# Sixteen gate tiles ahead of time instead of eighteen, and eight merged pairs instead of seven

## The chip, the cores and the metric

One core of a Trainium2 chip runs the whole kernel in one launch. The metric is the device time in microseconds (us), the median of several runs. TensorE is called PE here, VectorE DVE, ScalarE ACT, GpSimd POOL and SyncE SP; SP issues the DMAs.

## The reference, cut to what matters

The reference runs a block of attention and of a long convolution, and then a second block on 1024 tokens of width 1024. All is float32. The change touches the second block's mixer:

```python
xn = rmsnorm(h, norm_mix_w)
proj = xn @ w_in                     # many parts; mg has 4 * 1024 columns
ya = hgrn2_branch(...); yb = ssd_branch(...); yc = gla_branch(...); yd = rglru_branch(...)
branch_out = einsum('blnw,nwd->blnd', stack(ya, yb, yc, yd), w_branch)
gates = sigmoid(mg).reshape(b, l, 4, 1024)
merged = sum(gates * branch_out, axis=2)
h = h + merged @ w_out
```

`mg` is the gates' product. In tiles of 128 channels by 1024 tokens it has 32 *gate tiles*, numbered 4 * channel tile + branch, and `branch_out` has 32 *branch tiles* of the same size. `hgrn2_branch` (4 heads) and `gla_branch` (4 heads, handled two at a time) are gated linear attention: `score[j, i]` in blocks of 128 tokens is built level by level, from neighbours outwards.

## The kernel before, in words

Every engine has its own list of instructions, written out in order, with waits on semaphores between the lists. Nothing is scheduled at run time.

**Dense jobs.** A product of a 128-channel weight tile with `xn` is a *job* of the class `Dense`. The jobs stand in one list, in the order of the `add` calls in `Mixer.__init__`. SP loads their weights into 4 slots in that order (`mixer_sp`), PE multiplies them in that order (`multiply(pe, segs)`), ACT moves the result from PSUM to SBUF in that order (`evict(act, segs)`). A job has two *segments* of 512 tokens; one segment is 8 matmuls of 128x512, which the profile shows as 16 records on line 122, since a float32 matmul has two.

**Fillings.** The mixer's stages (`gated_pe`, `ssd_pe`, `lru_pe`) put segments of the job list between their own small matmuls. In the gated stage, `fills(g)` says how many segments follow each step of tile g: "v" (turning the values), levels 0 to 7, "k", "u", "o" and "end". Tiles 0 to 3 are the four hgrn2 heads, tiles 4 and 5 hold two gla heads each (`H = 2`).

**A level of a gated tile.** Level n is 8 small products a head into PSUM (`gated_pe`, line 2514). DVE multiplies each head's result with a mask (`mask`, lines 2678 for level 0 and 2682 after it), adds it to the score (`accumulate`, line 2691), and makes the exponents (lines 2644, 2645) and factors (lines 2663, 2664) of later levels; ACT takes the exponentials (line 2564). There are two PSUM buffers. A tile of one head uses them in turn, one a level; a tile of two heads uses both in every level:

```python
if u >= 2:
    pe.wait_ge(M.masked, u + H - 2)       # u counts head-levels; H heads in this tile
for c in range(LT):
    for h in range(H):
        mm = pe.matmul(ps[:, (u + h) % 2, queries], left[t.rows[h], at], right[t.rows[h], queries], ...)
M.dense.multiply(pe, fill.get(n, 0))
```

So in tiles 4 and 5 the matmuls of level n + 1 wait until DVE has masked both heads of level n.

**Where the gate tiles are made.** `SPILLED` gate tiles are ordinary jobs among the fillings. Each goes from PSUM into one of three ring buffers (`into_ring`, `gate`), SP stores it to DRAM (`spill`) and brings it back in the merge (`bring_back`), where ACT takes the sigmoid. A ring buffer can be written again when its former content is freed; the ring's uses are numbered in the order of the `into_ring` calls. The rest of the gate tiles is made in the merge, two at a time: `GATE_PAIRS` pairs, each a 2x2 block product of two weight tiles with `xn`'s halves in seven block products instead of eight (`product_pe`, line 3464; 4 matmuls each). DVE makes sums of the weights (`pair_weights_dve`) and of the products (`gate_pair_dve`), ACT takes two sigmoids. The halves of `xn` are combined once (`gate_turn_dve`).

**The merge.** `merge_pe` first runs the branch jobs of the spilled tiles, then for each pair its seven products and its two branch jobs (two segments of 4 matmuls each):

```python
for i in range(GATE_PAIRS):
    for name in PRODUCTS:
        product_pe(pe, M, name, i)
    dense.multiplied += SEG * 2
    dense.multiply(pe, SEG * 2)
```

DVE multiplies each branch result with its gate (line 3285) and adds up (line 3292).

Of tiles 4 and 5 the list of fillings is, before: the rest of tile 5's inputs (gq1, gk1, gv2, gv3), gate6, gate7, gg0, gg1, gate8 to gate10, gg2, gg3: 13 jobs, 26 segments, 13 a tile.

Of the kernel before, what the change touches and what calls it, by code (L numbers as in the profile page):

```python
# [80 lines left out]
class Dense:  # L81
# [10 lines left out]
    def add(self, name, *args, **kw):  # L92
        self.at[name] = len(self.jobs)
        self.order.append(sum(1 for job in self.jobs if job.last))
        self.jobs.append(Job(*args, **kw))
# [2039 lines left out]
KEY = 128  # L2135
LEVELS = 7
SH = 8
SPILLED = 18
FT = 22
PLAIN = 2  # L2140
GATE_PAIRS = (4 * DT - SPILLED) // 2
OUT_PAIRS = DT // 2
# [30 lines left out]
class Mixer:  # L2173


    def __init__(self, ph, mem, A, K, shared):
# [93 lines left out]
        def into_ring(name, w, func, after=None):  # L2270
            n = len(self.ring_use)
            self.ring_use[name] = n
            if after is None and n >= 3:
                after = (self.freed[n % 3], 16 * (n // 3))
            add(name, w, xn, self.ring[:, n % 3], func, after=after)

        def gate(n):
            into_ring(f"gate{n}", A["w_gates"][n], ACT.Copy)
# [22 lines left out]
        def last_inputs(m):  # L2301
            add(f"gq{m}", w["gq"][m], xn, tiles[4 + m].q, scale=64 ** -0.5, after=(self.factored, 16 * (3 + m)))
            add(f"gk{m}", w["gk"][m], xn, tiles[4 + m].k, after=(self.factored, 16 * (3 + m)))
            turned = (self.ab_filled, use["v", 3 + m, m] + 1)
            for h in range(2):
                add(f"gv{2 * m + h}", w["gv"][2 * m + h], xn, tiles[4 + m].raws[h], after=turned)
# [3 lines left out]
        low_gate(1)  # L2310
        into_ring("hg3", w["hg"][3], ACT.Copy)
        last_inputs(1)
        gate(6)
        gate(7)
        into_ring("gg0", w["gg"][0], ACT.Copy)
        into_ring("gg1", w["gg"][1], ACT.Copy)
        for n in range(8, 11):
            gate(n)
        into_ring("gg2", w["gg"][2], ACT.Copy)
        into_ring("gg3", w["gg"][3], ACT.Copy)  # L2320
# [4 lines left out]
            into_ring(f"lg{t}", w["lg"][t], ACT.Gelu_apprx_tanh)  # L2325
        for t in range(4):
            into_ring(f"z{t}", w["sz"][t], ACT.Silu)
        for n in range(11, SPILLED):
            gate(n)
        for n in range(4 * DT):  # L2330
            if n < SPILLED:
                self.ring_use[f"back{n}"] = len(self.ring_use)
# [7 lines left out]
        for n in range(FT):  # L2340
            add(f"g{n}", w_in[n][:, 0:DT], xn, self.ring[:, n % 3], ACT.Silu, after=(self.ffn_norm.rooted, self.ffn_norm.parts + 2),
                each=(self.ffn_norm.normed, self.ffn_norm.tiles) if n == 0 else None, last=n < PLAIN)
            add(f"u{n}", w_in[n][:, DT:2 * DT], xn, last=n < PLAIN)
        self.spills = [f"gate{n}" for n in range(11)]
        self.spills += [f"{kind}{t}" for t in range(4) for kind in ("lx", "lg")]
        self.spills += [f"gate{n}" for n in range(11, SPILLED)]

    def next_inputs(self, h, w):

# [19 lines left out]
def fills(g):  # L2369

    if g < 3:
        return {"v": 1, 1: 1, 2: 1, 3: 1, 4: 1, 5: 1, 6: 1, 7: 2, "k": 1, "u": 1, "o": 1}
    if g == 3:
        return {"v": 2, 0: 2, 1: 1, 2: 1, 3: 1, 4: 1, 5: 1, 6: 1, 7: 2, "k": 2, "u": 1, "o": 1}
    return {"v": 1, 0: 1, 1: 1, 2: 1, 3: 1, 4: 1, 5: 1, 6: 1, 7: g - 3, "k": 1, "u": 1, "o": 1, "end": 5 - g}


def prefetch_sp(sp, Y, M):
# [10 lines left out]
def mixer_sp(sp, M, x_in):  # L2389
    A, dense, Z = M.A, M.dense, M.shared  # L2390
    lag = dense.slots + 1
    spilled_at = {dense.at[name] + lag: name for name in M.spills}
    back_at = {dense.at[f"branch{n - 3}"] + lag: n for n in range(3, SPILLED)}
    for i in range(dense.slots, len(dense.jobs)):
# [5 lines left out]
        if i in back_at:  # L2400
            bring_back(sp, M, back_at[i])
        if i == dense.at[f"gate{SPILLED - 1}"] + lag:
            for n in range(3):
# [57 lines left out]
def bring_back(sp, M, n):  # L2461

    use = M.ring_use[f"back{n}"]
    M.await_free(sp, f"gate{n}")
    if n < 3:
        sp.wait_ge(M.freed[use % 3], 16 * (use // 3))
    else:
        sp.wait_ge(M.dense.emptied[1], M.dense.evicted_at(f"branch{n - 3}"))
    sp.dma_start(M.ring[:, use % 3], M.A["spill"][M.spills.index(f"gate{n}")]).then_inc(M.ring_in[use % 3], 16)
# [13 lines left out]
def gated_pe(pe, M, g):  # L2483
    t, ps, ab, before, ident = M.tiles[g], M.ps, M.ab, M.before[g], M.ident
    H, fill = t.H, fills(g)
    for h in range(H):
        if M.use["v", g, h]:
# [69 lines left out]

def gated_act(act, M, g):
    t, before, fill = M.tiles[g], M.before[g], fills(g)
    evict = M.dense.evict  # L2560
    def decays(n):
# [1579 lines left out]
```

## Time and profile before

| | |
|---|---|
| three runs | 4558.88, 4559.82, 4560.01 us; median 4559.82 |
| profiled execution | 4557.41 us, its span 4555.6 us |
| PE busy | 4445.8 us, 98% of the span |
| DVE, ACT, POOL busy | 47%, 22%, 1% |
| mean granted clock of PE | 0.99 of full speed |
| gated tiles 4 and 5 | from about 2506 to 2762 us |
| the merge's pairs of gate tiles | 3355 to 3619 us |

A row of the timeline gives the start, the time from the first record's start to the last one's end, the engine, the line, the operation, the tiles and shapes, the number of records and, in brackets, the idle time before it with what ended it. Matmuls are pipelined, so the end of a row lies a little behind the start of the next; differences of starts are used.

### The profile page before, as it was taken

What the parts mean: (1) busy time and instruction counts of PE and PEld (TensorE: products, weight loads), DVE (VectorE), ACT (ScalarE), POOL (GpSimd) and SP (SyncE); (2) the same over time, 40 slices, a digit from 0 to 9 for tenths busy, and PEclk for the clock granted to TensorE, in tenths of its full rate; (3) what the DMA queues carried; (4) which work ended last, traced back from release to release, by engine and by line L of the source; (5) the groups of instructions that cost most, each with busy time, mean ns of one, the idle gap of its engine ahead of it and who ended that gap; (6) DMA issues with size and microseconds to landing.
All of it is one profiled execution on the core that took longest, in us unless ns stands there. A gap on an engine that the chain in (4) does not pass through costs nothing.

```text
span 4555.6 us, 39229 instructions
## 1 busy us (share of the span) xinstructions
PE 4445.8 (98%) x16324; PEld 2215.3 (49%) x16324; DVE 2143.9 (47%) x2537; ACT 1014.0 (22%) x1357; POOL 52.7 (1%) x43
## 2 busy tenths in 40 slices
PE   7999999999999999999999999999999999999998
PEld 3446666543444444445555554444444444444444
DVE  4555555324455788834444454226533453333412
ACT  3135555212222100013333223223200010000000
POOL 0000000001000000000000000000000000000000
PEclk9999999999999999999999999999999999999999
DMA  6200000221233322221101111112321221111211
GB/s 260 76 28 11 6 11 11 104 74 42 97 105 126 129 88 88 106 84 42 46 33 33 33 47 37 42 50 82 105 66 44 83 79 37 46 46 43 79 47 54
DMA packets 111389, 298.77 MB, mean 66 GB/s; under 512 B 25798, under 2 KB 43974, under 8 KB 106475
## 3 DMA queue, kind: packets, MB, share of 16 engines
q1 hardware_dynamic: 94284, 284.72, 17.7%
q10 hardware_dynamic: 16928, 11.54, 0.8%
q8 instruction: 130, 2.13, 0.2%
q14 instruction: 47, 0.38, 0.0%
HBM read 236.92 MB, written 59.31 MB: 65 GB/s over the span
## 4 chain that ended last, share of the span: by engine, by line
PE 65%; DVE 9%; issue 1%; ACT 1%; POOL 0%; DMA 0%; DVEq 0%; SPq 0%; POOLq 0%
PE late_dense L122 31%; PE late_four L3464 11%; PE late_two L3464 5%; PE late_four L3694 3%; PE late_four L1453 2%; PE late_four L2514 2%; PE late_dense L3694 2%; PE late_two L3694 1%; PE late_four L1699 1%; PE late_four L1434 1%; PE late_two L1647 1%; PE late_two L2868 0%; PE late_two L2870 0%; PE late_two L2540 0%; DVE arena L2031 0%
## 5 line engine op out<-in xcount | busy, mean ns | idle before, releaser
L122 PE MATMUL late_dense<-arena 128*128 128x512 f32 x3944 | 1737.8, 597 | 7.8 <-ACT arena L1805 4.1
L122 PEld LDWEIGHTS late_dense<-arena 128*128 128x128 f32 x3944 | 746.0, 191 | 919.8 <-issue 907.7
L3464 PE MATMUL late_four<-arena 128*128 128x512 f32 x1160 | 504.5, 592 | 0.0
L135 ACT ACTIVATE arena<-late_dense 128x512 f32<-128x512 f32 x198 | 118.0, 597 | 1067.3 <-PE late_dense L122 1039.3
L3464 PEld LDWEIGHTS late_four<-arena 128*128 128x128 f32 x1160 | 220.4, 190 | 277.4 <-issue 273.8
L122 PE MATMUL attn_dense<-arena 128*128 128x512 f32 x640 | 281.3, 597 | 4.1 <-ACT arena L637 2.1
L3464 PE MATMUL late_two<-arena 128*128 128x512 f32 x576 | 253.4, 592 | 0.0
L3513 DVE TENSOR_TENSOR arena<-late_four,arena 128x512 f32<-128x512 f32 x145 | 98.8, 690 | 299.2 <-PE late_four L3464 295.0
L839 PE MATMUL attn_dense<-matrices,arena 128*128 128x128 f32 x1280 | 187.5, 282 | 18.2 <-ACT arena L885 16.1
L122 PEld LDWEIGHTS attn_dense<-arena 128*128 128x128 f32 x640 | 121.0, 191 | 158.6 <-issue 153.2
L3464 PEld LDWEIGHTS late_two<-arena 128*128 128x128 f32 x576 | 109.4, 190 | 137.8 <-issue 136.3
L839 PEld LDWEIGHTS attn_dense<-matrices,arena 128*128 128x128 f32 x1280 | 135.3, 141 | 72.2 <-issue 32.1
L915 DVE TENSOR_REDUCE arena<-attn_aux 128x1 f32<-128x1280 f32 x64 | 95.5, 1492 | 145.0 <-PE attn_far L819 90.2
L885 ACT ACTIVATE arena<-attn_dense 128x512 f32<-128x512 f32 x192 | 107.8, 596 | 242.1 <-PE attn_dense L839 233.7
L808 PE MATMUL attn_aux<-arena 64*128 64x512 f32 (+1 forms) x384 | 155.8, 539 | 1.6 <-ACT arena L770 0.8
L808 PE MATMUL attn_far<-arena 64*128 64x512 f32 (+1 forms) x384 | 155.9, 539 | 0.0
L852 PE MATMUL attn_dense<-arena 128*64 128x128 f32 x2560 | 153.9, 275 | 0.8 <-DVE arena L922 0.8
L852 PEld LDWEIGHTS attn_dense<-arena 128*64 128x64 f32 x2560 | 138.4, 137 | 11.6 <-ACT arena L885 10.6
L3694 PE MATMUL late_four<-arena 128*128 128x512 f32 x320 | 139.0, 592 | 0.0
L3513 DVE TENSOR_TENSOR arena<-late_two,arena 128x512 f32<-128x512 f32 x72 | 49.4, 691 | 154.3 <-PE late_two L3464 152.3
L1434 PE MATMUL late_four<-arena 128*128 128x512 f32 x256 | 113.2, 595 | 6.6 <-DVE arena L1469 6.6
L3531 ACT ACTIVATE arena<-arena 128x512 f32<-128x512 f32 x40 | 25.2, 630 | 402.0 <-DVE arena L3513 402.0
(408 smaller groups left out, 4778.1 us busy)
## 6 DMA issues: line engine op xcount, KB each, us to landing
arena<-in_ada_w SPq DMA_DIRECT2D x12, 2048.0 KB, 7.8
arena<-in_w_ffn_in SPq DMA_DIRECT2D x44, 512.0 KB, 4.1
arena<-in_hy_w_in SPq DMA_DIRECT2D x32, 512.0 KB, 3.4
spectrum<-arena SPq DMA_DIRECT2D x8, 2048.0 KB, 8.1
arena<-spectrum SPq DMA_DIRECT2D x8, 2048.0 KB, 11.6
arena<-in_w_gates SPq DMA_DIRECT2D x32, 512.0 KB, 3.3
spill<-arena SPq DMA_DIRECT2D x26, 512.0 KB, 4.5
arena<-spill SPq DMA_DIRECT2D x26, 512.0 KB, 4.4
```

The lines of the kernel that those rows point to most:

```text
L122: mm = pe.matmul(self.ps[:, n % SEG], self.wbuf[:, slot, k], job.rhs[:, k, cols], start=(job.first and k == 0), stop=(job.last and k == kt ...
L135: act.activation(job.out[:, cols], self.ps[:, n % SEG], job.func, scale=job.scale, bias=job.bias).then_inc(self.emptied[n % SEG], 1)
L808: mm = pe.matmul(Y.scores[e][:, lo:hi], Y.Q[rows, p, tokens], keys, start=True, stop=(p < 4))
L839: tr = pe.transpose(bank[:, n * P:(n + 1) * P], Y.probs[:, s % 2, e, k * P:(k + 1) * P], Y.ident)
L852: mm = pe.matmul(bank[64 * e:64 * e + 64, 0:P], v, Y.turned[:, s % 2, 4 * (k // 2) + 2 * e + k % 2], start=(k == 0), stop=(k == NT - 1))
L885: act.activation(dst, src, ACT.Copy).then_inc(sem, 1)
L915: dve.reduce_max(Y.top[:, at:at + 1], Y.scores[e][:, 0:N], AX_X).then_inc(Y.topped, 1)
L1434: mm = pe.matmul(Y.group[:, 2 * a + part], Y.pair_tables[f][:, LT * part + r + 4 * k], rhs[:, r + 4 * k], start=(k == 0), stop=(k == 1))
L1453: mm = pe.matmul(Y.group[:, bank], filter_block(Y, kind, r, sign), rhs[:, r], start=(at == 0), stop=(at == 1))
L3464: mm = pe.matmul(product_bank(M, name, i), left[:, k], right[:, k], start=(k == 0), stop=(k == 3))
L3513: dve.tensor_tensor(out, product_bank(M, product, i), other, ALU.add).then_inc(M.summed_up, 1)
L3694: mm = pe.matmul(bank, left[:, k], right[:, k], start=(first and k == 0), stop=(last and k == count - 1), skip_group_check=True)
```

## The change

`SPILLED` goes from 18 to 16, so `GATE_PAIRS` from 7 to 8: gate tiles 16 and 17 are no longer jobs among the fillings but the first pair of the merge. Between tile 5's inputs and the ssd stage there are three gate jobs (6 to 8) in place of five (6 to 10); the list for tiles 4 and 5 is now gq1, gk1, gv2, gv3, gg0, gg1, gate6, gate7, gate8, gg2, gg3: 11 jobs. The seven gate jobs after `z3` are renumbered. `fills(g)` of tiles 4 and 5 has no filling at levels 0 and 2 any more. The list of stored tiles follows.

```diff
-SPILLED = 18
+SPILLED = 16
...
         last_inputs(1)
-        gate(6)
-        gate(7)
         into_ring("gg0", w["gg"][0], ACT.Copy)
         into_ring("gg1", w["gg"][1], ACT.Copy)
-        for n in range(8, 11):
+        for n in range(6, 9):
             gate(n)
...
-        for n in range(11, SPILLED):
+        for n in range(9, SPILLED):
             gate(n)
...
-        self.spills = [f"gate{n}" for n in range(11)]
+        self.spills = [f"gate{n}" for n in range(9)]
         self.spills += [f"{kind}{t}" for t in range(4) for kind in ("lx", "lg")]
-        self.spills += [f"gate{n}" for n in range(11, SPILLED)]
+        self.spills += [f"gate{n}" for n in range(9, SPILLED)]
...
-    return {"v": 1, 0: 1, 1: 1, 2: 1, 3: 1, 4: 1, 5: 1, 6: 1, 7: g - 3, "k": 1, "u": 1, "o": 1, "end": 5 - g}
+    return {"v": 1, 1: 1, 3: 1, 4: 1, 5: 1, 6: 1, 7: g - 3, "k": 1, "u": 1, "o": 1, "end": 5 - g}
```

## Rows read from the trace of the kernel before

**Rows 1.** The page: busy time of PE, and its granted clock in 40 slices.

```profile
PE 4445.8 (98%) x16324; PEld 2215.3 (49%) x16324; DVE 2143.9 (47%) x2537; ACT 1014.0 (22%) x1357; POOL 52.7 (1%) x43
...
PEclk9999999999999999999999999999999999999999
```

**Rows 2.** Windows: length, then busy us of PE, PEld, DVE, ACT, POOL; granted clock; DMA.

```profile
2599.00:2727.00 128.00, 125.75 (x578) 67.28 (x573) 62.79 (x76) 30.00 (x36) 0.00 (x0) 1.00 0.15 50
...
3355.00:3619.00 264.00, 264.00 (x616) 116.85 (x615) 86.53 (x133) 18.96 (x21) 0.00 (x0) 1.00 0.17 59
```

**Rows 3.** Timeline of PE, tile 4: levels 0, 1, 3 (L2514), fillings behind 0 to 2.

```profile
2514.78 2.06 PE L2514 MATMUL late_four<-arena 64*128 64x128 f32 x32
2516.77 7.13 PE L122 MATMUL late_dense<-arena 128*128 128x512 f32 x16
2523.84 2.00 PE L2514 MATMUL late_four<-arena 64*128 64x64 f32 x32
2525.77 7.13 PE L122 MATMUL late_dense<-arena 128*128 128x512 f32 x16
...
2534.76 7.13 PE L122 MATMUL late_dense<-arena 128*128 128x512 f32 x16
2541.83 2.00 PE L2514 MATMUL late_four<-arena 64*128 64x64 f32 x32
```

**Rows 4.** Timeline of PE, tile 5: filling of level 0, level 1, and level 6.

```profile
2643.76 7.13 PE L122 MATMUL late_dense<-arena 128*128 128x512 f32 x16
2650.82 2.00 PE L2514 MATMUL late_four<-arena 64*128 64x64 f32 x32
...
2701.82 2.00 PE L2514 MATMUL late_four<-arena 64*128 64x64 f32 x32 [0.93 <-DVE arena L2682]
```

**Rows 5.** Timeline of DVE, tile 4's levels 0 to 2, then tile 5's level 5.

```profile
2516.87 2.36 DVE L2678 TENSOR_TENSOR arena<-late_four,arena 128x1024 f32<-128x1024 f32 x2 [6.33 <-PE late_four L2514]
...
2520.95 0.69 DVE L2664 TENSOR_TENSOR arena<-arena 128x512 f32<-128x512 f32 x1
...
2534.86 1.29 DVE L2682 TENSOR_TENSOR arena<-late_four,arena 128x512 f32<-128x512 f32 x2 [4.10 <-PE late_four L2514]
...
2700.39 1.28 DVE L2682 TENSOR_TENSOR arena<-late_four,arena 128x512 f32<-128x512 f32 x2
```

**Rows 6.** Timeline of PE in the merge: 17 branch tiles, then pair 0.

```profile
3238.38 116.97 PE L122 MATMUL late_dense<-arena 128*128 128x512 f32 x272 [2.51 <-DVE arena L3285]
3355.19 13.90 PE L3464 MATMUL late_four<-arena 128*128 128x512 f32 x32
...
3379.22 13.90 PE L122 MATMUL late_dense<-arena 128*128 128x512 f32 x32
3392.95 10.46 PE L3464 MATMUL late_four<-arena 128*128 128x512 f32 x24
```

**Rows 7.** Timeline of PE in the long convolution, and windows of 1 us there.

```profile
1914.70 2.02 PE L1647 MATMUL late_two<-arena 128*128 128x128 f32 x16 [0.83 <-DVE arena L2071]
1919.23 14.38 PE L1647 MATMUL late_two<-arena 128*128 128x128 f32 x112 [2.51 <-DVE arena L2074]
...
1920.00:1921.00 1.00, 1.00 (x8) 1.00 (x7) 0.08 (x1) 0.00 (x0) 0.00 (x0) 0.53 0.06 16
1921.00:1922.00 1.00, 1.00 (x6) 1.00 (x6) 0.00 (x0) 0.00 (x0) 0.00 (x0) 0.50 0.00 0
1922.00:1923.00 1.00, 1.00 (x7) 1.00 (x6) 0.73 (x1) 0.00 (x0) 0.00 (x0) 0.50 0.00 0
1923.00:1924.00 1.00, 1.00 (x9) 1.00 (x8) 0.36 (x1) 0.00 (x0) 0.00 (x0) 0.77 0.00 0
```

**Rows 8.** Tile 4's one idle row of PE, and windows behind two idle times.

```profile
2590.49 1.06 PE L2523 MATMUL late_two<-matrices,arena 128*128 128x128 f32 x8 [1.90 <-DVE arena L2717]
...
2591.00:2595.00 4.00, 4.00 (x15) 2.09 (x13) 3.97 (x10) 1.02 (x1) 0.00 (x0) 1.00 0.00 0
...
3239.00:3242.00 3.00, 3.00 (x9) 1.33 (x8) 0.00 (x0) 0.99 (x1) 0.00 (x0) 1.00 0.52 176
```

## The prediction

> **What bounds the kernel now.** I read the page's busy times and granted clock first, then the windows of the two stages that the change touches, then the timelines of PE and DVE there. PE is busy for 98% of the span at the full clock level, 2.4 GHz [rows 1], so every PE instruction counts unless it fills time in which PE would wait anyway. In tile 5's stretch PE is busy for 125.75 of 128 us and DVE for 62.79, in the merge's pairs PE for all of 264 us and DVE for 86.53 [rows 2]. In these averages PE is the bound of both stages, and DVE could take more. The reader is to see in the timeline what the average hides. Level matmuls and fillings alternate without a gap [rows 3], but while a filling of 7 us runs, DVE does the masking that the next level waits for [rows 5]. The filling is work and cover at once.
>
> **What is removed.** Tiles 4 and 5 lose the segment behind level 0 and the one behind level 2, four in all. From the filling's start to the next level's start is 2523.84 - 2516.77 = 7.07 us at level 0 and 2541.83 - 2534.76 = 7.07 at level 2 [rows 3]; tile 5 has the same pitch at level 0, 7.06 [rows 4], and again at its level 2. 4 x 7.07 = 28.28 us.
>
> **What appears at level 0.** With two heads both PSUM buffers are in use at each level, so level 1's matmuls wait for both masks of level 0. These start at 2516.87, 0.10 behind the matmuls, and take 2.36, to 2519.23 [rows 5]. From the end of a mask to PE's start I take 0.15: tile 5's masks end at 2700.39 + 1.28 = 2701.67 and PE, which waited for them, starts at 2701.82 [rows 4, 5]. So level 1 starts at 2519.38, and PE waits 2519.38 - 2516.77 = 2.61 us.
>
> **What appears at level 2.** Its masks are half as wide: 0.10 behind the matmuls and 1.29 long [rows 5], plus 0.15: 1.54 us of waiting. DVE has to be free at that time, so I follow it on. In the new order level 1's matmuls run from 2519.38 for 1.93 us (2525.77 - 2523.84 [rows 3]), to 2521.31. DVE is done with the factors for level 2 at 2520.95 + 0.69 = 2521.64 [rows 5] and starts level 1's masks then, 0.3 us late; masks, two sums, two exponents and two factors are eight operations. The four behind level 0's masks end 2521.64 - 2519.23 = 2.41 us after them, 0.60 each, so eight take 4.8, to about 2526.5. Level 1's filling still covers them: it ends at 2521.31 + 7.07 = 2528.38. So DVE is idle when level 2's matmuls end, and the 1.54 stand. ACT's exponentials are a level ahead and are not what ends the wait. Level 3 keeps its filling, in which DVE catches up before the norm of the tile before. Queued behind PE's new waits are only the level matmuls and the next filling; ACT and SP wait for that filling's result with 7 us in hand.
>
> Both tiles: 2 x (2.61 + 1.54) = 8.30 us. The gated stage gets shorter by 28.28 - 8.30 = 19.98 us, not by 28.28.
>
> **What is added in the merge.** A pair's seven products take 3379.22 - 3355.19 = 24.03 us of PE, and its two branch tiles 3392.95 - 3379.22 = 13.73 [rows 6]. The branch tiles are done in either kernel (the 17 plain ones in 116.97 us are 6.88 each [rows 6]), so the pair costs 24.03. PE has no idle time there [rows 2], so all of it is on the path. DVE gets seven product sums and four weight sums, ACT one copy and two half-tile sigmoids; DVE has 264 - 86.53 us free over seven pairs, 25 us a pair, which covers eleven operations of some 0.7. Were that cover gone, they would cost 7.6 us. Weight sums and loads of the new first pair come where those of the old one came, two branch tiles earlier.
>
> **What is moved, and costed at nothing.** gq1 to gv3 are done one to four steps later, still before tile 5 begins. gg0 and gg1 come earlier, well before their sigmoid at tile 5's level 3. gate6 takes the ring buffer of the last hgrn2 gate, freed in tile 4's level 5; gate7 and gate8 wait for the buffers of gg0 and gg1 at tile 5's levels 4 and 6, as gate9 and gate10 do now. SP's order of loads, stores and returns around them is the same, with two stores and two returns fewer, and ACT has four evictions and two sigmoids fewer. PE hides all of this. If one of these waits did reach PE, it would cost at most the part of a filling, under 7 us. The later pairs' products take PSUM banks one place on, with the same distance of six between uses.
>
> Without the clock the sum is 24.03 - 19.98 = +4.05 us.
>
> **The clock.** No row shows level matmuls of two heads with more than 0.93 us of idle time between them [rows 4], so I bound this cost from rows. In the long convolution PE did 2.02 us of narrow matmuls and waited 2.51; less than 1 us after it started again, the granted clock fell from 2.4 to 1.2 GHz, and over four windows of 1 us it lost 0.47 + 0.50 + 0.50 + 0.23 = 1.70 us of full-speed work [rows 7]. Against this, an idle time of 2.51 between full 128x512 matmuls in the merge, and one of 1.90 at tile 4's end, were followed by the full clock [rows 6, 8]. So one new gap costs between 0 and 1.70 us, and four between 0 and 6.8. The new gaps have narrow matmuls on both sides: 64x128 and 64x64 at level 0, 64x64 twice at level 2. That is nearest to the row in which the clock fell, so I take three falls in four gaps, 5.10 us.
>
> The Trainium skill's "TensorE: Matmul & The Clock Gate" (section "A second HAM failure mode: psum-queue depth-cycling") says that a kernel in which PE idled briefly and often between groups of matmuls, while cycling through PSUM banks, had its clock swing between the two levels and lost throughput. By that rule all four gaps fall and the sum is +10.9; the trace agrees at 1920 us and disagrees at 3239 [rows 7, 8].
>
> **Sum.** +4.05 + 5.10 = +9.15 us on the profiled execution's 4557.41 us, 4566.6. The median of the runs lies 2.41 above that execution; on it, 4559.82 + 9.15 = 4569.0. About 0.2% is what a measurement of this kernel can tell from no change; that is 9.12 us, so the forecast lies on that line.
>
> **Rivals.**
> - *Waits, but the clock holds.* None or one of the gaps brings a fall: +4.05 to +5.75, 4563.9 to 4565.6. For it: rows 8, and that the gaps of level 2 are shorter than 1.90. Against it: the narrow work on both sides. It decides if the granted clock in tiles 4 and 5 stays at 1.00. This lies on the "no change" side.
> - *The change pays.* PE doesn't wait at levels 1 and 3 because the masks are ready in time: 24.03 - 28.28 = -4.25, 4555.6. For it: DVE is busy for half of the stage only [rows 2]. Against it: the wait's condition needs both heads' masks, and these can't begin before the matmuls end. It decides at the first start of level 1. Even this is less than 0.2%: no case that I can price reaches faster by more.
> - *DVE falls behind.* In tile 5 PE already waits 0.93 us for masks at level 6 [rows 4]. If the shorter levels 0 to 3 push DVE's norm work back, the waits at levels 4 to 7 grow, to as much as one level's eight operations, 4.8 us, in each tile: 4.05 + 9.6 = +13.65 with no fall, 4573.5. For it: the 0.93. Against it: the filling of level 3 stays, and DVE is idle before it. It decides if PE waits more than 0.93 us at a level behind the third.
>
> **How the numbers follow.** Two to four falls: 0.70 (7.45, 9.15 or 10.85 us; 0.20, 0.28 and 0.22 of the whole). Clock holds: 0.18. The change pays: 0.05. DVE behind: 0.07. The time is that of three falls, 4569.0. Slower by over 0.2% are four falls, half of three falls and nearly all of DVE behind: 0.22 + 0.14 + 0.07 = 0.43. Faster by over 0.2%: 0.02, for what I don't see. The rest, 0.55, is within 0.2%. The range from 4562.5 to 4572.5 takes in the clock rival with some 1.4 us for the runs' spread below it, and all falls with 1.8 above; it leaves out the change that pays and most of DVE behind.
>
> **What would show it.** In tiles 4 and 5 of the changed profile: an idle time of about 2.6 us before the matmuls of level 1 and 1.5 before level 3, put down to DVE's mask lines; four gaps in all. The stretch from level 0 to level 3 shrinks from 2541.83 - 2514.78 = 27.05 us to about 17.1 (plus up to 1.7 for a fall). The granted clock is below 1.00 in tiles 4 and 5, by 5 us of full-speed work in all. In the merge there are eight pairs of 37.76 us, with no idle time of PE, and 15 plain branch tiles before them. Wrong would be gaps of another length, no fall or one, or PE idle in the merge.

## The result and the profile after

| | before | after |
|---|---|---|
| median of 13 runs | 4559.28 us (4555.73 to 4561.71) | 4568.52 us (4564.73 to 4570.67) |
| profiled execution, its span | 4557.41, 4555.6 | 4569.41, 4567.6 |

The ratio is 1.002, 95% interval 1.0012 to 1.0028: 9.24 us slower, 5.5 to 12.8 by the interval (0.0012 and 0.0028 of 4559.28). The forecast was +9.15.

The page after, to be read against [rows 1]: PE is busy for 5.9 us more, and the mean granted clock of the profiled execution goes from 0.990 to 0.988. Neither says where the time went.

```profile
PE 4451.7 (97%) x16316; PEld 2218.6 (49%) x16316; DVE 2150.5 (47%) x2548; ACT 1012.4 (22%) x1354; POOL 52.7 (1%) x43
```

The two edits therefore have to be read in their stages. The timeline of PE in tile 4, from level 0 (L2512 is the old L2514), against [rows 3]:

```profile
2519.41 2.06 PE L2512 MATMUL late_four<-arena 64*128 64x128 f32 x32
2523.99 2.21 PE L2512 MATMUL late_four<-arena 64*128 64x64 f32 x32 [2.53 <-DVE arena L2676]
2526.14 8.56 PE L122 MATMUL late_dense<-arena 128*128 128x512 f32 x16
2534.63 2.00 PE L2512 MATMUL late_four<-arena 64*128 64x64 f32 x32
2538.10 2.63 PE L2512 MATMUL late_four<-arena 64*128 64x64 f32 x32 [1.47 <-DVE arena L2680]
2540.66 9.83 PE L122 MATMUL late_dense<-arena 128*128 128x512 f32 x16
2550.32 1.88 PE L2552 MATMUL late_two<-arena,matrices 128*128 128x512 f32 x4
```

and the same place in tile 5:

```profile
2641.37 2.06 PE L2512 MATMUL late_four<-arena 64*128 64x128 f32 x32
2645.96 2.00 PE L2512 MATMUL late_four<-arena 64*128 64x64 f32 x32 [2.53 <-DVE arena L2676]
2647.89 7.13 PE L122 MATMUL late_dense<-arena 128*128 128x512 f32 x16
2654.96 2.00 PE L2512 MATMUL late_four<-arena 64*128 64x64 f32 x32
2658.42 3.40 PE L2512 MATMUL late_four<-arena 64*128 64x64 f32 x32 [1.47 <-DVE arena L2680]
2661.76 9.02 PE L122 MATMUL late_dense<-arena 128*128 128x512 f32 x16
2670.61 1.88 PE L2552 MATMUL late_two<-arena,matrices 128*128 128x512 f32 x4
```

Two things are to be seen. First, level 1 and level 3 each begin behind an idle time that DVE's mask ends. By differences of starts, less the 1.99 us (level 0) or 1.93 us (the others) that a level's matmuls take undisturbed, the waits are 2.59, 1.54, 2.60 and 1.53 us: 8.26 together. Second, behind three of these four gaps the same work takes longer. In tile 4, level 1's matmuls take 2.15 us in place of 1.93 and the filling behind them 8.49 in place of 7.07; at tile 5's level 1 nothing takes longer. The windows there tell why (length, busy us of PE, PEld, DVE, ACT, POOL, then granted clock, DMA):

```profile
2523.00:2530.00 7.00, 6.01 (x38) 3.89 (x39) 7.00 (x12) 1.06 (x1) 0.00 (x0) 0.76 0.00 0
...
2538.00:2547.00 9.00, 8.90 (x41) 5.24 (x42) 5.96 (x10) 1.06 (x1) 0.00 (x0) 0.62 0.00 0
2641.00:2652.00 11.00, 8.47 (x79) 5.92 (x77) 8.54 (x13) 3.23 (x4) 0.00 (x0) 1.00 0.16 49
...
2658.00:2666.00 8.00, 7.58 (x38) 5.18 (x39) 6.29 (x11) 1.06 (x1) 0.00 (x0) 0.57 0.00 0
```

The granted clock was at its lower level, 1.2 GHz, for part of the first, second and fourth window and full in the third. By starts this cost (2.15 - 1.93) + (8.49 - 7.07) = 1.64 us at tile 4's level 0, (2.56 - 1.93) + (9.66 - 6.97) = 3.32 at its level 2 and (3.34 - 1.93) + (8.85 - 6.97) = 3.29 at tile 5's level 2: 8.25 us. Here 6.97 is what the filling behind level 3 took in the kernel before:

```profile
2543.76 7.13 PE L122 MATMUL late_dense<-arena 128*128 128x512 f32 x16
2550.73 1.45 PE L2554 MATMUL late_two<-arena,matrices 128*128 128x512 f32 x3
```

By the windows the dearer falls are longer, not deeper: (1 - 0.76) x 7.00 = 1.7 us of full-speed time are lost in the first and (1 - 0.62) x 9.00 = 3.4 in the second, so the lower level lasted twice as long there.

The merge, against [rows 6]: the plain branch tiles, pair 0's products, its branch tiles, then pair 1; behind it the window of all eight pairs.

```profile
3227.82 103.24 PE L122 MATMUL late_dense<-arena 128*128 128x512 f32 x240 [0.73 <-DVE arena L3283]
3330.89 13.90 PE L3462 MATMUL late_four<-arena 128*128 128x512 f32 x32
...
3354.93 13.90 PE L122 MATMUL late_dense<-arena 128*128 128x512 f32 x32
3368.66 10.46 PE L3462 MATMUL late_four<-arena 128*128 128x512 f32 x24
...
3392.69 13.90 PE L122 MATMUL late_dense<-arena 128*128 128x512 f32 x32
```

```profile
3330.00:3633.00 303.00, 303.00 (x707) 134.14 (x706) 98.28 (x150) 21.68 (x24) 0.00 (x0) 1.00 0.16 57
```

A pair has a pitch of 3392.69 - 3354.93 = 37.76 us, its products 3354.93 - 3330.89 = 24.04, PE is never idle and the clock is full; 240 records for 272 are two plain branch tiles fewer.

**The two profiled executions, piece by piece** (12.0 us apart):

| stretch | after less before |
|---|---|
| up to tile 4's first step (2506.08 before, 2510.70 after), 3.8 of it more lost to the clock | +4.62 |
| tiles 4 and 5 by starts (-28.27 fillings, +8.26 waits and +8.25 clock add up to it within 0.03) | -11.73 |
| tile 5's end to the first pair: two plain branch tiles fewer (-13.76), 1.7 less lost to the clock in the ssd stage, 1.78 less waiting as the merge opens (2.51 [rows 6], now 0.73) | -17.2 |
| one more pair with its branch tiles | +37.76 |
| the rest, 1.3 less lost to the clock | -1.5 |

What is lost to the clock here is PE's busy time x (1 - granted clock), summed over windows of 2 us. What the change does in the stages that it touches is -11.73 + 24.04 = +12.3 us in this pair of executions. The other pieces add up to -0.3. They come from stretches whose matmuls the diff leaves as they were, and one by one they are not small: a change of 9 us can't be read off two spans. Whether the 1.78 us as the merge opens are the change's is open (last section).

### The profile page after: what moved, and what is told of

Same layout as the page of the kernel before. It is cut to its first block, busy times and chain, and to the rows that moved or that the text cites. A ratio compares the mean times of both kernels' runs of the same rounds, so it can differ in the third digit from the quotient of the medians.

```text
span 4567.6 us, 39219 instructions
## 1 busy us (share of the span) xinstructions
PE 4451.7 (97%) x16316; PEld 2218.6 (49%) x16316; DVE 2150.5 (47%) x2548; ACT 1012.4 (22%) x1354; POOL 52.7 (1%) x43
## 4 chain that ended last, share of the span: by engine, by line
PE 65%; DVE 9%; issue 1%; ACT 1%; POOL 0%; DMA 0%; DVEq 0%; SPq 0%; POOLq 0%
PE late_dense L122 31%; PE late_four L3462 11%; PE late_two L3462 5%; PE late_four L3692 3%; PE late_four L1453 2%; PE late_four L2512 2%; PE late_dense L3692 2%; PE late_two L3692 1%; PE late_four L1699 1%; PE late_four L1434 1%; PE late_two L1647 1%; PE late_two L2866 0%; PE late_two L2868 0%; PE late_two L2538 0%; DVE arena L2031 0%
## 5 line engine op out<-in xcount | busy, mean ns | idle before, releaser
L122 PE MATMUL late_dense<-arena 128*128 128x512 f32 x3880 | 1715.6, 599 | 6.0 <-ACT arena L1805 4.1
L122 PEld LDWEIGHTS late_dense<-arena 128*128 128x128 f32 x3880 | 736.4, 192 | 907.8 <-issue 896.1
L3462 PE MATMUL late_four<-arena 128*128 128x512 f32 x1200 | 522.0, 592 | 0.0
L852 PEld LDWEIGHTS attn_dense<-arena 128*64 128x64 f32 x2560 | 138.4, 137 | 11.6 <-ACT arena L885 10.6
L3692 PE MATMUL late_four<-arena 128*128 128x512 f32 x320 | 139.0, 592 | 0.0
L1434 PE MATMUL late_four<-arena 128*128 128x512 f32 x256 | 113.2, 595 | 6.6 <-DVE arena L1469 6.6
```

Source lines behind the costliest of these rows:

```text
L122: mm = pe.matmul(self.ps[:, n % SEG], self.wbuf[:, slot, k], job.rhs[:, k, cols], start=(job.first and k == 0), stop=(job.last and k == kt ...
L852: mm = pe.matmul(bank[64 * e:64 * e + 64, 0:P], v, Y.turned[:, s % 2, 4 * (k // 2) + 2 * e + k % 2], start=(k == 0), stop=(k == NT - 1))
L1434: mm = pe.matmul(Y.group[:, 2 * a + part], Y.pair_tables[f][:, LT * part + r + 4 * k], rhs[:, r + 4 * k], start=(k == 0), stop=(k == 1))
L3462: mm = pe.matmul(product_bank(M, name, i), left[:, k], right[:, k], start=(k == 0), stop=(k == 3))
L3692: mm = pe.matmul(bank, left[:, k], right[:, k], start=(first and k == 0), stop=(last and k == count - 1), skip_group_check=True)
```

## The experiments

Each run stood beside runs of the kernel before on the same chip; differences are against these.

**The fillings moved, no eighth pair.** Eighteen gate tiles and seven pairs as before; the four segments of levels 0 and 2 stand behind the end of their tile. No work is added or left out.

```diff
-    return {"v": 1, 0: 1, 1: 1, 2: 1, 3: 1, 4: 1, 5: 1, 6: 1, 7: g - 3, "k": 1, "u": 1, "o": 1, "end": 5 - g}
+    return {"v": 1, 1: 1, 3: 1, 4: 1, 5: 1, 6: 1, 7: g - 3, "k": 1, "u": 1, "o": 1, "end": 7 - g}
```

> The kernel before, with the fillings of levels 0 and 2 of tiles 4 and 5 taken out and two more segments at each tile's end; 18 gate tiles stay spilled and there is no eighth pair. The work is that of before, so only the waits and the clock can change the time. Theory (waits and clock): the four gaps of 2.6 and 1.5 us appear, 8.3 us, and falls of the clock worth 4 to 8 us, so 12 to 16 us slower than before, 4571 to 4576. Rival (the clock is not a cost of these gaps): 8.3 us slower, about 4567.5. Rival (the loss lies in the merge, the gated stage loses nothing): within 2 us of before.

Measured: 4576.23 us against 4559.34, ratio 1.0036 (1.0022 to 1.005), +16.9. PE's waits in tiles 4 and 5 (us in total, times, longest), and windows around the four gaps:

```profile
PE late_four L2514 <- DVE arena L2678: 5.1, 2, 2.5
PE late_four L2514 <- DVE arena L2682: 3.9, 3, 1.5
```

```profile
2500.00:2530.00 30.00, 27.46 (x150) 16.82 (x149) 10.42 (x16) 8.72 (x10) 0.00 (x0) 0.94 0.06 19
2530.00:2560.00 30.00, 28.53 (x142) 15.43 (x140) 16.12 (x26) 10.22 (x10) 0.00 (x0) 0.89 0.06 18
2640.00:2670.00 30.00, 27.47 (x130) 14.63 (x130) 10.87 (x16) 6.26 (x8) 0.00 (x0) 0.94 0.16 53
2670.00:2700.00 30.00, 27.22 (x169) 15.33 (x168) 19.48 (x23) 12.76 (x13) 0.00 (x0) 0.94 0.05 18
```

These are the waits of the kernel after to the digit (the third on L2682 is the old 0.93). The clock is under 1.00 in all four windows, one for each gap: here all four gaps brought a fall, tile 5's level 0 too, which kept the full clock in the kernel after. By differences of starts they cost 1.63, 3.33, 1.69 and 1.70 us, 8.35 together. The measured 16.9 - 8.3 leaves 8.6 for the clock. The expected range ended at 16, 0.9 too low: its upper end for the clock, 8 us, was too small. So the price of the unfilled levels is the waits and about as much again, and it has nothing to do with the merge.

**The eighth pair alone.** The kernel after with the fillings of before at all levels; two gate tiles that nobody reads (`spare0`, `spare1`) are made there, and stored, as extra work.

```diff
+        for n in range(2):
+            into_ring(f"spare{n}", A["w_gates"][n], ACT.Copy)
...
+        self.spills += ["spare0", "spare1"]
...
-    return {"v": 1, 1: 1, 3: 1, 4: 1, 5: 1, 6: 1, 7: g - 3, "k": 1, "u": 1, "o": 1, "end": 5 - g}
+    return {"v": 1, 0: 1, 1: 1, 2: 1, 3: 1, 4: 1, 5: 1, 6: 1, 7: g - 3, "k": 1, "u": 1, "o": 1, "end": 5 - g}
...
```

> The changed kernel with all fillings of before: the two gate tiles taken out are replaced by two spare products with weights of gate tiles 0 and 1, which are stored and never used. So the pair is added and nothing is saved. Theory: 24.0 us slower than before, 4583.3, no idle time of PE in tiles 4 and 5 at levels 1 and 3 and the clock at 1.00 there. Rival (the pair also costs something outside its own products, by DVE or by loads): more than 26 us slower. Rival (part of the pair is covered): less than 22.

Measured: 4581.69 against 4559.34, ratio 1.005 (1.0037 to 1.0063), +22.4. The window over tiles 4 and 5:

```profile
2500.00:2730.00 230.00, 225.86 (x1064) 120.80 (x1063) 114.41 (x146) 62.39 (x71) 0.00 (x0) 1.00 0.12 40
```

With the fillings back the clock is full, and the only wait for masks is the old 0.93 us. The pair costs its 24.03 within what this measurement can tell. Against it the kernel after is 13.2 us faster; its fillings gave 28.28, its waits took 8.26, so 28.28 - 8.26 - 13.2 = 6.8 are left for the clock, by a difference of medians (the interval of this run alone is 12 us wide).

**The gaps bridged.** The kernel after; behind levels 0 and 2 of tiles 4 and 5 PE does two and one full-width matmuls whose result nobody reads, while it would wait anyway.

```diff
+        if H == 2 and n in (0, 2):
...
+            for _ in range(2 if n == 0 else 1):
+                pe.matmul(d.ps[:, bank], ident, M.xn[:, 0, 0:BANK], start=True, stop=True)
```

> The changed kernel with idle work of PE in the gaps: two matmuls of 128x512 (1.72 us) behind level 0 and one (0.86 us) behind level 2 of tiles 4 and 5, into the PSUM bank that the next filling overwrites; their results are not used. They are shorter than the gaps, so the waits stay. Theory (the clock falls because PE is idle or nearly so there): the clock stays at 1.00 in tiles 4 and 5 and the time is that of the waits alone, 4 us over before, 5 us under the changed kernel, about 4563.5. Rival (the falls don't cost anything that counts): the time of the changed kernel, 4568.5. Rival (added PE work delays the levels): slower than the changed kernel by up to 5 us.

Measured: 4561.83 against 4559.34, ratio 1.0009 (1.0 to 1.0017). That is 6.7 us less than the kernel after by the medians (the two intervals, 1.0 to 1.0017 and 1.0012 to 1.0028, just overlap), with six idle-time matmuls more. The timeline of tile 4 and the window over both tiles:

```profile
2514.62 2.06 PE L2512 MATMUL late_four<-arena 64*128 64x128 f32 x32
2516.60 1.98 PE L2521 MATMUL late_dense<-arena,matrices 128*128 128x512 f32 x4
2519.21 2.00 PE L2512 MATMUL late_four<-arena 64*128 64x64 f32 x32 [0.62 <-DVE arena L2682]
2521.14 7.13 PE L122 MATMUL late_dense<-arena 128*128 128x512 f32 x16
2528.20 2.00 PE L2512 MATMUL late_four<-arena 64*128 64x64 f32 x32
2530.14 1.12 PE L2521 MATMUL late_dense<-arena,matrices 128*128 128x512 f32 x2
2531.67 2.00 PE L2512 MATMUL late_four<-arena 64*128 64x64 f32 x32 [0.41 <-DVE arena L2686]
```

```profile
2500.00:2730.00 230.00, 223.80 (x1091) 121.39 (x1090) 117.14 (x154) 62.55 (x70) 0.00 (x0) 1.00 0.10 33
```

Level 1 starts 2519.21 - 2514.62 = 4.59 us behind level 0, as in the kernel after (4.58), and level 3 starts 3.47 behind level 2 in both: the waits for DVE are untouched. Only the clock differs, and the filling is back at 7.06. The clock is thus a cost of its own, and here useless matmuls in a wait paid for themselves. They shorten the idle time (to 0.62 and 0.41 us) and put full-width work next to it at once; which of the two kept the clock up isn't shown.

**Fillings taken from one-head tiles.** An eighth pair too (against the kernel before), but the four segments come from level 2 of tiles 0 to 3, whose levels use the PSUM buffers in turn; tiles 4 and 5 are filled as before. The order of the gate jobs follows.

```diff
-        return {"v": 1, 1: 1, 2: 1, 3: 1, 4: 1, 5: 1, 6: 1, 7: 2, "k": 1, "u": 1, "o": 1}
+        return {"v": 1, 1: 1, 3: 1, 4: 1, 5: 1, 6: 1, 7: 2, "k": 1, "u": 1, "o": 1}
...
-        return {"v": 2, 0: 2, 1: 1, 2: 1, 3: 1, 4: 1, 5: 1, 6: 1, 7: 2, "k": 2, "u": 1, "o": 1}
+        return {"v": 2, 0: 2, 1: 1, 3: 1, 4: 1, 5: 1, 6: 1, 7: 2, "k": 2, "u": 1, "o": 1}
```

> The eighth pair of the changed kernel, but the four segments are taken from level 2 of the one-head tiles 0 to 3, where the two PSUM buffers alternate between levels; tiles 4 and 5 have the fillings of before. Theory (the waits come from two heads using both buffers): no wait at level 3 of tiles 0 to 3, no fall there, and the time is 24.0 - 4 x 6.95 = 3.8 us under before, about 4555.5. Rival (any level without filling makes PE wait for DVE's masks): four gaps of about 1 us and some falls, 0 to 6 us over before.

Measured: 4554.07 against 4559.34, ratio 0.999 (0.9981 to 0.9998), -5.3. PE's only wait for a mask, the old one, and the window over all six gated tiles:

```profile
PE late_four L2514 <- DVE arena L2682: 0.9, 1, 0.9
...
2047.00:2730.00 683.00, 678.08 (x2712) 369.22 (x2711) 317.96 (x439) 225.08 (x243) 0.00 (x0) 1.00 0.11 37
```

No wait for masks is added, and the clock stays full. So "fewer products in the merge for fewer fillings" pays as such, by 0.9 to 8.7 us by the interval; with the 6.93 us that a filling of level 2 takes in a one-head tile (2111.73 to 2118.66 in the kernel before) the sum is 24.03 - 4 x 6.93 = -3.7. The loss of the change is in where the fillings were taken.

**Half buffers in tiles 4 and 5.** The kernel after; from level 1 on each head's PSUM buffer is used as two halves in turn, so level 3 writes where level 1 wrote, and waits for level 1's masks only. Level 1 still waits for level 0, which fills a whole buffer.

```diff
-        if u >= 2:
+        if H == 2 and n >= 2:
+            pe.wait_ge(M.masked, u - H)
+        elif u >= 2:
             pe.wait_ge(M.masked, u + H - 2)
+        base = BANK * (n % 2) if H == 2 and n else 0
...
```

> The kernel after, with each PSUM buffer of tiles 4 and 5 used as two halves in turn from level 1 on, so that level 3 waits only for the masks of level 1. Theory (each wait of PE and the clock that falls behind it cost time separately): the two idle times before level 3 (1.47 us idle, 1.54 and 1.53 by starts) go, and with them the falls behind level 2 (3.32 and 3.29 us in the profiled execution of the kernel after, 1.7 by the forecast). The two idle times before level 1 stay at 2.5 us, and so does what the clock takes behind level 0 (0 to 1.6 each). So 3.1 + 3.4 to 6.6 = 6.5 to 9.7 us less than the kernel after: 4558.8 to 4562.0. Rival (only the wait itself costs, the clock would fall anyway somewhere near): 3.1 less, 4565.4. Rival (levels 4 and 5 are then late by what level 3 gained): no change, 4568.5, with new idle time of PE before level 4 or 5. All against 4568.5 and 4559.3 before.

Measured: 4561.20 against 4561.41, ratio 1.0002 (0.9994 to 1.0011); 7.3 us less than the kernel after by the medians, 9.45 by the two differences to the kernel before (whose median is 2.1 us higher here). Tile 4's timeline, then the windows behind level 0 of tiles 4 and 5:

```profile
2520.27 2.06 PE L2515 MATMUL late_four<-arena 64*128 64x128 f32 x32
2524.86 3.00 PE L2515 MATMUL late_four<-arena 64*128 64x64 f32 x32 [2.54 <-DVE arena L2679]
2527.78 9.44 PE L122 MATMUL late_dense<-arena 128*128 128x512 f32 x16
2537.16 3.79 PE L2515 MATMUL late_four<-arena 64*128 64x64 f32 x64
2540.87 7.13 PE L122 MATMUL late_dense<-arena 128*128 128x512 f32 x16
```

```profile
2523.00:2530.00 7.00, 5.14 (x35) 4.01 (x36) 6.29 (x10) 1.06 (x1) 0.00 (x0) 0.69 0.00 0
...
2641.00:2652.00 11.00, 8.52 (x44) 4.97 (x45) 9.58 (x14) 1.06 (x1) 0.00 (x0) 0.84 0.01 1
```

Levels 2 and 3 run as one group of 64 records: the wait before level 3 is gone, with the fall behind it, and so is the old 0.93 us of tile 5. What stays is level 1's wait (2.60 by starts) with the clock falls behind level 0, of 3.30 and 1.64 us here. In this execution waits fell by 3.06 + 0.93 and the clock's loss from 8.25 to 4.94, 7.3 in all. That level 0's fall in tile 4 cost 3.30 where the expectation had at most 1.6 is a miss: the same gap cost 1.64 in the kernel after. Tile 5's level 0, which brought no fall in the kernel after, cost 1.64 here, the upper end of what was expected.

**Nine pairs.** Against the kernel after: levels 2 of all six tiles unfilled (half buffers in tiles 4 and 5), and levels 4 and 6 of tile 0; level 0 of tiles 4 and 5 filled as before.

```diff
-SPILLED = 16
+SPILLED = 14
...
+    if g == 0:
+        return {"v": 1, 1: 1, 3: 1, 5: 1, 7: 2, "k": 1, "u": 1, "o": 1}
...
-    return {"v": 1, 1: 1, 3: 1, 4: 1, 5: 1, 6: 1, 7: g - 3, "k": 1, "u": 1, "o": 1, "end": 5 - g}
+    return {"v": 1, 0: 1, 1: 1, 3: 1, 4: 1, 5: 1, 6: 1, 7: g - 3, "k": 1, "u": 1, "o": 1, "end": 5 - g}
...
```

> A ninth pair of the merge too: level 2 is unfilled in all six gated tiles (tiles 4 and 5 with half buffers from level 1 on, as in the run beside this one), levels 4 and 6 of tile 0 are unfilled as well, and level 0 of tiles 4 and 5 is filled as before. Theory (a filling can go wherever the next level finds a free buffer, and PE then never waits): 2 more pairs for 4 fewer tiles cost 2 x 24.03 = 48.06 and 8 fillings of 7.07 give 56.56, so 8.5 us less than before: 4550.8, 3.3 less than with the four fillings taken from one-head tiles alone (4554.1), with no new idle time of PE and a granted clock of 1.00 in the gated stage. Rival (tile 0's levels 4 and 6 or level 3 of tiles 4 and 5 find their exponents or factors late, DVE being behind): a new wait of 1 to 2 us at each of up to four places, 4554 to 4558. Rival (the clock falls at the unfilled levels because fewer wide matmuls stand between the narrow ones, without PE waiting): granted clock under 1.00 there, 1.7 to 3.3 us a fall, over 4556.

Measured: 4549.27 against 4561.41, ratio 0.9976 (0.9966 to 0.9985): 12.1 us faster, 6.8 to 15.5 by the interval, and the fastest of all kernels here. PE's waits in the gated stage (for the norm, for the last factors and for an eviction, none of them for a mask), and the window over it:

```profile
PE late_two L2557 <- DVE arena L2753: 2.6, 2, 1.3
PE late_two L2526 <- DVE arena L2722: 2.0, 1, 2.0
PE late_two L2491 <- ACT arena L135: 0.8, 1, 0.8
```

```profile
2047.00:2730.00 683.00, 677.63 (x2729) 370.80 (x2728) 321.63 (x446) 228.26 (x249) 0.00 (x0) 1.00 0.11 36
```

The expected 8.5 us lies inside the interval; the waits and the clock are as the theory has them, and neither rival's mark is there.

## Why the prediction was right, step by step

- *Fillings removed, 28.28 us.* Right: the starts of tiles 4 and 5, less waits and clock, leave 28.24 in the two executions.
- *Waits of 2.61 and 1.54 us.* Right to 0.02 each; the sum was 8.30, measured 8.26. The waits are DVE's start behind PE, its mask and the way back, none of which a busy share shows.
- *The pair, 24.03 us, all on the path.* Right: 24.04, no idle time of PE, full clock. The weight sums of the new first pair brought no wait.
- *The moves, costed at nothing.* Right for PE's waits in the stage: none but the masks' was added.
- *The clock: three falls in four gaps, 5.10 us.* The mechanism was right (the clock falls behind the new gaps, and that costs time of its own), the size too small. That the narrow matmuls on both sides are what makes a gap bring a fall was argued from one row and isn't tested. The count was met in this execution (with the fillings moved all four gaps fell), but two of the three falls cost 3.3 us where the nearest row [rows 7] had 1.70. The four measures give 8.25 (this trace), 8.6 (fillings moved), 6.8 (against the pair alone) and 6.7 (gaps bridged); the last three hang on differences of medians whose intervals are 7 to 13 us wide. A fifth takes in every execution: (1 - mean granted clock) x span is 54.5 us in the mean of the 13 executions of the kernel after and 48.0 in the mean of 21 of the kernel before, 6.5 more (the clock is given to 0.001, 4.6 us in one execution, so only such means tell). By the same means the run with the gaps bridged has 47.7 and the one with the fillings moved 57.6. "Between 0 and 1.70 us" for a gap was too narrow a bound, taken from a single fall. As the prediction took the rule of the Trainium skill's "TensorE: Matmul & The Clock Gate" ("A second HAM failure mode: psum-queue depth-cycling"), all four gaps fall; the trace of the kernel after agrees for three, and one of its two gaps of 2.53 us kept the full clock, while the trace with the fillings moved agrees for all four.
- *The total, +9.15 against +9.24.* That it came within 0.1 us is luck: the clock's term was too small, and 4.05 with a clock of 6.5 to 8.6 is +10.6 to +12.7. The interval of the measurement, 5.5 to 12.8, holds both. What makes up the 1.3 to 3.4 us between these sums and +9.24 isn't shown; pieces outside the change differ by as much from one execution to another, as the table shows.
- *The rivals.* "The clock holds" and "the change pays" are refuted by the windows and the waits; "DVE falls behind" too, since the wait at tile 5's level 6 is still 0.93 and no later level has a longer one.

What stays open: why one of two equal gaps brings a fall and the other none, and why the lower level lasts twice as long at one time as at another. In one execution each of three kernels (after, fillings moved, half buffers) the gap of tile 4's level 0 cost 1.64, 1.63 and 3.30 us by the clock, and that of tile 5's level 0 nothing, 1.69 and 1.64: which gap falls isn't a property of the gap alone.

## What to carry to other kernels

A filling is cover as well as work. Before one is taken away, find which buffer the next step writes and whose mask or copy frees it: where buffers take turns nothing waits (the one-head tiles), where a step uses them all the whole chain of the other engine shows. And price a new gap of a PE that was never idle at more than its length, because the clock can fall behind it: here the gaps cost 8.3 us and the clock 6.5 to 8.6. If work has to leave a stage, take it from a step that has a second buffer.

## What the runs showed of the hardware

The clock also fell where the profile shows no idle time of PE. In the ssd stage of the kernel after PE did nothing but matmuls with 8 rows of output from 2865.68 to 2871.22. The clock fell in the last of them and stayed low into the filling:

```profile
2869.46 1.83 PE L2840 MATMUL late_two<-arena 8*128 8x512 f32 x3
2871.22 10.09 PE L122 MATMUL late_dense<-arena 128*128 128x512 f32 x16
```

```profile
2860.00:2882.00 22.00, 22.00 (x129) 11.65 (x129) 8.35 (x9) 6.47 (x7) 0.00 (x0) 0.84 0.15 49
```

PE is busy for all 22 us, and the filling behind takes 10.03 us by starts, where fillings at the full clock take about 7. This happens at the four places of that stage in both kernels; summed over windows of 2 us, busy time x (1 - granted clock), it takes 17.1 us before and 15.4 after. Up to tile 4's first step the same sum is 16.6 before and 20.4 after. So most of what the table puts down to stretches with the same matmuls is the clock, which differed between the two executions.

The wait as the merge opens is for a stored gate tile to come back. ACT's first sigmoid there, in the kernel after:

```profile
3225.89 1.06 ACT L3221 ACTIVATE arena<-arena 128x1024 f32<-128x1024 f32 x1 [3.74 <-DMA arena<-spill]
```

and in the kernel before:

```profile
3236.45 1.06 ACT L3223 ACTIVATE arena<-arena 128x1024 f32<-128x1024 f32 x1 [5.51 <-DMA arena<-spill]
```

Counted from the moment that ACT was ready, the tile came 1.8 us sooner. PE's wait there was between 0.7 and 2.9 us over the eight kernels shown; with one profile of each, what part of that is the kernel's and what the execution's is open.
